# Routing stage reordered: attention half of the mixing product beside the group norm, gates folded into weights, placement lists made during expert 0's block

**Profile.** The page is one execution under the profiler, slowest core; times in us unless marked ns, Lnnn a source line. Parts: engine busy times, 40 slices in busy tenths (PEclk is TensorE's granted clock), DMA queues, the critical chain, the costliest instruction groups (busy, mean ns, idle before and its releaser), DMA issues. The chain is left out here.

```text
span 1876.5 us, 21937 instructions
## 1 busy us (share of the span) xinstructions
PE 1557.0 (83%) x8825; PEld 788.7 (42%) x8825; DVE 648.5 (35%) x1174; ACT 280.8 (15%) x514; POOL 165.2 (9%) x133
## 2 busy tenths in 40 slices
PE   2978809548874955999999999999999999999950
PEld 2756307347772443434333434444444444343310
DVE  5981796663344655111110111011011011101128
ACT  1323305523222010000000000000010010001001
POOL 1331000011113001000000000000000000000024
PEclk9989859869796966999999999999999999999985
DMA  9841960000002342998999999999999999998983
GB/s 348 298 163 42 216 179 1 6 19 3 3 3 89 138 145 89 373 403 323 357 418 418 371 357 418 427 418 388 412 388 374 406 389 370 418 386 320 424 314 129
DMA packets 99294, 504.00 MB, mean 269 GB/s; under 512 B 12616, under 2 KB 22517, under 8 KB 49845
## 3 DMA queue, kind: packets, MB, share of 16 engines
q1 hardware_dynamic: 81720, 464.01, 63.3%
q0 software_dynamic: 5808, 20.45, 3.1%
q10 hardware_dynamic: 11664, 18.12, 2.7%
HBM read 471.61 MB, written 30.93 MB: 268 GB/s over the span
## 5 line engine op out<-in xcount | busy, mean ns | idle before, releaser
L1657 PE MATMUL ps_big<-w_gu_raw,xT_big 128*128 128x512 f32 x704 | 310.2, 599 | 0.0
L1662 PE MATMUL ps_small<-w_gu_raw,xT_small 128*64 128x512 f32 x1088 | 242.3, 596 | 3.5 <-DMA w_gu_raw<-w_gu_dram 3.5
L1657 PEld LDWEIGHTS ps_big<-w_gu_raw,xT_big 128*128 128x128 f32 x704 | 132.6, 191 | 164.4 <-issue 162.8
L1887 DVE COPY hT_small<-ps_small 128x512 f32<-128x512 f32 x17 | 11.8, 692 | 476.4 <-PE ps_small L1652 476.4
L1668 PE MATMUL ps_y<-w_out_sb,hT_big 128*128 128x512 f32 x352 | 156.3, 597 | 0.0
L1662 PEld LDWEIGHTS ps_small<-w_gu_raw,xT_small 128*64 128x64 f32 x1088 | 74.6, 137 | 149.6 <-issue 138.4
L1675 PE MATMUL ps_y<-w_out_sb,hT_small 128*64 128x512 f32 x544 | 121.5, 596 | 3.4 <-DMA w_out_sb<-w_dn_dram 3.4
L1908 DVE TENSOR_SCALAR cat_tm<-ps_small 128x512 f32<-128x512 f32 x17 | 11.8, 692 | 318.9 <-PE ps_small L1662 318.9
L1662 PE MATMUL ps_big<-w_gu_raw,xT_big 128*64 128x512 f32 x448 | 99.2, 595 | 0.0
L1668 PEld LDWEIGHTS ps_y<-w_out_sb,hT_big 128*128 128x128 f32 x352 | 65.1, 190 | 78.0 <-issue 77.7
L1803 ACT ACTIVATE cat_tm<-cat_tm 128x1024 f32<-128x1024 f32 (+1 forms) x18 | 16.0, 890 | 454.2 <-DVE cat_tm L1895 454.2
(11 more groups left out here) (381 smaller groups left out, 1973.5 us busy)
## 6 DMA issues: line engine op xcount, KB each, us to landing
w_gu_raw<-w_gu_dram SPq DMA_DIRECT2D x256, 1024.0 KB, 12.8
w_out_sb<-w_dn_dram SPq DMA_DIRECT2D x128, 1024.0 KB, 13.0
w_out_sb<-w_ada_dram SPq DMA_DIRECT2D x48, 512.0 KB, 6.6
y_dram<-cat_tm SPq DMA_DIRECT2D x56, 256.0 KB, 4.9
y_dram<-modb ACTq DMA_DIRECT2D x11, 512.0 KB, 7.6
w_in_sb<-w_in_dram ACTq DMA_DIRECT2D x5, 1024.0 KB, 8.9
y_dram<-y_small ACTq DMA_DIRECT2D x34, 128.0 KB, 7.1
w_out_sb<-w_out_dram SPq DMA_DIRECT2D x1, 4096.0 KB, 16.2
```

The costliest lines, as they stand in the source:

```text
L1657: last = pe.matmul(ps[:, q, :], xT[:, n, :], wg[n][:, q * 512:(q + 1) * 512], start=False, stop=(n == NG - 1))
L1662: last = pe.matmul(ps[HB * (q % 2):HB * (q % 2) + HB, q // 2, :], xT[:, n, 0:HB], wg[n][:, q * 512:(q + 1) * 512], start=False, stop=(n == ...
L1887: v.tensor_copy(hT_s[:, :], hT_s_ps).then_inc(hs_ready, 1)
```

**Old kernel.**

- time, median of 3: 1885.17 us (1884.62 to 1885.64)
- profiled execution: time / span: 1878.43 us / 1876.5 us
- PE / PEld / DVE / ACT / POOL busy: 83% / 42% / 35% / 15% / 9%
- granted TensorE clock, whole span: 0.913 of full speed

**Computes.**

```python
o = ((o - mu) * rsqrt(var + GN_EPS)) * ln_w + ln_b          # group norm over 8 heads of 64
o_rwkv = (o + sum(r * k * r_k) * v) * g                       # bonus, then gate
mix = concatenate([o_rwkv, o_dsa]) @ w_out                    # 512 x 1024 @ 1024 x 1024
x = layernorm(alpha * x + (1 + gt1) * mix, ln1_g, ln1_b)
u = x * (1 + sc2) + sh2
logits = u @ w_router + b_router                              # 32 experts, top 4, softmax
for each block of rows (one expert):                          # tokens grouped by expert
    gu = u[tok] @ w_gu[e] + b_gu[e]                           # 1024 -> 2048
    h = (clip(up) + 1) * gate * sigmoid(1.702 * gate)
    out = h @ w_dn[e] + b_dn[e]                               # 1024 -> 1024
x = layernorm(alpha * x + (1 + gt2) * sum(gates * out), ln2_g, ln2_b)
```

**Patch.**

- Scan no longer does the group norm. At its start VectorE adds 1 to the gate row, makes `v * bonus + ln_b` in four tiles and has it stored to DRAM with the sigmoid of the gate; in each of the four rounds it multiplies two of the eight parts of `w_out` by the gate row.
- Route loads these back, does the group norm on VectorE and ScalarE alone, and issues the attention half of the product (columns 512 to 1023) for three tiles between the gate products. The layer norm's modulation is folded into its rows.
- Route makes only the list of the tokens of expert 0 (`ids_first`); counts are taken with BF16 zeros and ones. The other lists, and the preparation of the biases, are made by VectorE in the experts' stage while PE multiplies expert 0's block, whose bias rows are then added in float32.
- Copies of the experts' results out of PSUM move from ScalarE to VectorE, where they are multiplied by the second gate row.
- Finish issues sixteen gathers with no buffer to wait for, sums the four rows and `alpha * x` on PE in PSUM, and does the layer norm on VectorE in fewer passes.

```diff
@@ scan, vector
+            v.tensor_scalar(gate1, gate1, 1.0, None, ALU.add).then_inc(gate1_ready, 1)
+            for i in range(NT):
+                v.tensor_tensor(vb[:, i, :].rearrange("p (a b) -> p a b", b=C), sh.v_tm[:, i, :].rearrange("p (a b) -> p a b", b=C),
+                                sh.bonus[:, i, :].rearrange("p (a b) -> p a b", b=1).broadcast_to([P, HEADS, C]), ALU.mult).then_inc(bonus_step, 1)
+            v.wait_ge(sw_in, 16)
+            for i in range(NT):
+                v.wait_ge(bonus_step, i + 1)
+                v.tensor_tensor(vb[:, i, :], vb[:, i, :], lnb[:, :], ALU.add).then_inc(vb_ready, 1)
...
+                for c in (2 * r, 2 * r + 1):
+                    v.tensor_tensor(sh.w_out[:, c, :], sh.w_out[:, c, :], gate1, ALU.mult).then_inc(w_scaled, 1)
@@ route, sync: the first loads
+            sp.dma_start(lnw, io["rwkv_ln_w"].broadcast_to([P, D_GROUP])).then_inc(gn_in, 16)
+            sp.dma_start(vb, sh.vb_dram[:, :].rearrange("p (a n) -> p a n", n=D_GROUP)).then_inc(gn_in, 16)
+            sp.dma_start(g2, io["rwkv_g2"][0]).then_inc(gn_in, 16)
+            sp.dma_start(gate_sig, sh.gate_dram[:, :]).then_inc(gn_in, 16)
...
             for n in range(EARLY):
+                if n == 5:
+                    sp.wait_ge(gate_free, NT)
@@ route, tensor: attended(i, q) is four matmuls of one tile, scanned(i) the other eight
+            attended(0, 0)
+            pe.wait_ge(gn_in, 64)
+            gate(0)
+            attended(0, 1)
+            attended(1, 0)
+            gate(1)
+            attended(1, 1)
+            turn_scan(0)
+            attended(2, 0)
+            gate(2)
+            attended(2, 1)
+            turn_scan(1)
+            scanned(0)
+            gate(3)
+            turn_scan(2)
+            scanned(1)
+            turn_scan(3)
+            scanned(2)
+            pe.wait_ge(half_ready, NT)
+            turn(0)
+            pe.wait_ge(x_taken, 1)
+            attended(3, 0)
+            pe.wait_ge(x_taken, 2)
+            pe.wait_ge(rw_in, 64)
+            logits(0)
+            turn(1)
+            attended(3, 1)
+            logits(1)
+            turn(2)
+            scanned(3)
+            logits(2)
+            turn(3)
+            logits(3).then_inc(logits_done, 1)
@@ route, vector: one tile of the layer norm
-                ln1(v.tensor_scalar(x, x, st[:, i, 12:13], st[:, i, 15:16], ALU.subtract, ALU.mult))
-                ln1(v.tensor_tensor(x, x, ln[:, 0, :], ALU.mult))
-                ln1(v.tensor_tensor(x, x, ln[:, 1, :], ALU.add))
...
+                v.scalar_tensor_tensor(u2[:, i % 2, :], x, mean, scale2, ALU.subtract, ALU.mult).then_inc(centred, 1)
...
+                v.scalar_tensor_tensor(u2[:, i % 2, :], u2[:, i % 2, :], rstd, shift2, ALU.mult, ALU.add).then_inc(u2_ready, 1)
+                v.scalar_tensor_tensor(x, x, mean, ln[:, 0, :], ALU.subtract, ALU.mult).then_inc(x_ready, 1)
...
+                v.scalar_tensor_tensor(x, x, rstd, ln[:, 1, :], ALU.mult, ALU.add)
@@ experts, tensor: the first block
+            def gate_first():
+                pe.wait_ge(sh.expert_bias_in, 192)
+                for q in range(4):
+                    if q == 2:
+                        pe.wait_ge(xb_ready, 1)
+                    pe.matmul(ps_b[:, q, :], sh.const("ones")[0:1, :], sh.bias_raw[0:1, q * 512:(q + 1) * 512], start=True, stop=False)
+                for n in range(NG):
+                    pe.wait_ge(g_in[n], 16)
+                    last = gate_full(ps_b, xT_b, n)
...
+                    if n == 0:
+                        pe.wait_ge(picks_ready, 1)
+                        pe.matmul(ps_y[0:1, 0, 0:BLOCKS], sh.const("own")[0:N_EXP, 0:1], sh.chooses[0:N_EXP, :], start=True, stop=True).then_inc(at_done, 1)
+                    if n in (2, 3):
+                        for k in range((n - 2) * 8, (n - 1) * 8):
+                            pe.wait_ge(hot_ready, k + 1)
+                            pe.matmul(ps_y[:, 1, 0:UNITS], Qh[:, k % 8, :], Rh[:, k % 8, :], start=(k == 0), stop=(k == NR - 1)).then_inc(ids_done, 1)
@@ finish, gpsimd and tensor
+            for n in range(NY):
+                i, j = divmod(n, 4)
+                pool.indirect_dma_start(yk[:, n, :], None, sh.y_dram, bass.IndirectOffsetOnAxis(ap=sh.rows_q[:, i, j:j + 1], axis=0)).then_inc(y_in[i], 16)
...
+            for i in range(NT):
+                pe.wait_ge(y_in[i], 64)
+                for q in range(2):
+                    for j in range(4):
+                        last = pe.matmul(total[32 * j:32 * j + 32, 2 * i + q, :], sh.weigh[:, 4 * i + j, :], yk[:, 4 * i + j, q * 512:(q + 1) * 512],
+                                         start=False, stop=True)
+                    last.then_inc(sum_done, 1)
```

More of the change, by code:

```diff
@@ L1013, in _ @@
                 last.then_inc(carry_done, 1)
[L1014 to L1019, removed]
         @block.scalar
@@ L1135, in _, with along @@
                 last.then_inc(carry_added, 1)
[L1137 to L1169, removed]
+def along(ap, n, at):
+    if at == 1:
+        return ap.rearrange("p (a m) -> p a m", a=1).broadcast_to([P, n, ap.shape[1]])
+    return ap.rearrange("p (m a) -> p m a", a=1).broadcast_to([P, ap.shape[1], n])
 def route(nc, io, sh):
-    NR = NT * TOP_E
     with ExitStack() as ctx:
@@ L1210, in route @@
-        sem = sh.sem
+        chosen_exact = e(nc.sbuf_tensor("chosen_01", [P, NT, N_EXP], BF16))
+        before_exact = e(nc.sbuf_tensor("before_01", [P, P], BF16))
+        ones_exact = e(nc.sbuf_tensor("ones_01", [P, P], BF16))
+        tmp = e(nc.sbuf_tensor("chosen_pairs", [P, 2, NT, N_EXP], F32))
+        Qf = e(nc.sbuf_tensor("slot_hot_first", [P, NT, P], F32))
+        first_two = [e(nc.psum_tensor(f"route_bank{n}", [P, 512], F32)) for n in range(2)]
+        mixed = e(nc.psum_tensor("route_mix", [P, 6, 512], F32))
@@ L1255, in _, with accumulator, attended, gate @@
             ident = sh.const("ident")
-            for j in range(KC):
-                if j >= 2:
-                    pe.wait_ge(catT_ready, j - 1)
-                for i in range(NT):
-                    last = pe.transpose(bank[j % 2][:, i * P:(i + 1) * P], sh.cat[:, i, j * P:(j + 1) * P], ident)
-                last.then_inc(cat_turned, 1)
-            pe.wait_ge(rw_in, 64)
-            pe.wait_ge(catT_ready, KC)
+            HALF = KC // 2
+            def accumulator(i, q):
+                return bank[2 + 2 * (i % 3) + q][:, :]
+            def attended(i, q):
+                for j in range(HALF, KC):
+                    pe.matmul(accumulator(i, q), catT[:, j, i * P:(i + 1) * P], sh.w_out[:, j, q * 512:(q + 1) * 512], start=(j == HALF), stop=False)
+            def gate(i):
+                if i:
+                    pe.wait_ge(gate_free, i)
+                pe.matmul(bank[0][:, :], gate_sig[:, i * P:(i + 1) * P], g2, start=True, stop=True).then_inc(gate_done, 1)
+            def turn_scan(i):
+                pe.wait_ge(gate_free, i + 1)
+                if i:
+                    pe.wait_ge(half_ready, i)
+                for j in range(HALF):
+                    last = pe.transpose(bank[1][:, j * P:(j + 1) * P], sh.cat[:, i, j * P:(j + 1) * P], ident)
+                last.then_inc(half_turned, 1)
+            def scanned(i):
+                pe.wait_ge(half_ready, i + 1)
+                for q in range(2):
+                    for j in range(HALF):
+                        last = pe.matmul(accumulator(i, q), catT[:, j, i * P:(i + 1) * P], sh.w_out[:, j, q * 512:(q + 1) * 512], start=False, stop=(j == HALF - 1))
+                last.then_inc(mix_done, 1)
             def turn(i):
@@ L1275, in logits @@
                 for j in range(KC):
-                    last = pe.matmul(bank[0][:, i * N_EXP:(i + 1) * N_EXP], u2T[:, j, i * P:(i + 1) * P], wr[:, j, :], start=(j == 0), stop=(j == KC - 1))
+                    last = pe.matmul(bank[4][:, i * N_EXP:(i + 1) * N_EXP], u2T[:, j, i * P:(i + 1) * P], wr[:, j, :], start=(j == 0), stop=(j == KC - 1))
                 return last
-            for i in range(NT):
-                if i >= 2:
-                    pe.wait_ge(gated, 2 * (i - 1))
-                for q in range(2):
-                    for j in range(KC):
-                        last = pe.matmul(bank[2 + 2 * (i % 2) + q][:, :], catT[:, j, i * P:(i + 1) * P], sh.w_out[:, j, q * 512:(q + 1) * 512],
-                                         start=(j == 0), stop=(j == KC - 1))
-                    last.then_inc(mix_done, 1)
-                if i >= 2:
-                    logits(i - 2)
-                if i:
-                    turn(i - 1)
@@ L1291, in _ @@
-            logits(NT - 2)
-            turn(NT - 1)
-            logits(NT - 1).then_inc(logits_done, 1)
+            for j in range(HALF, KC):
+                if j >= HALF + 2:
+                    pe.wait_ge(catT_ready, j - HALF - 1)
+                for i in range(NT):
```

(114 more changed lines are left out.)

399 lines of the change are left out of this document (208 added, 191 removed).

**Forecast.** Bounds: VectorE and PE chains from scan to the first expert block, PE with the weight stream close behind in the expert stage, VectorE and GpSimd in finish. Savings of 45 us in front and 24 in finish, 69, gave 1816 us, range 1804 to 1832.

**After the run.** New time over old: 0.9629, so faster.

| | before | after |
|---|---|---|
| time, median | 1885.16 us (1884.62 to 1885.64) | 1814.33 us (1813.76 to 1818.38) |
| ratio | | 0.9629, 95% interval 0.9612 to 0.9646 |
| profiled execution: time / span | 1878.43 / 1876.5 us | 1814.41 / 1812.6 us |
| PE / DVE / POOL busy in the span | 83% / 35% / 9% | 87% / 36% / 7% |

The kernel is 70.8 us faster, 3.7%. The two spans differ by 63.9 us only. The table counts from one event to the next, so that it can be seen where they differ.

The account below looks back on a forecast made before the run.

Parts of the forecast that it names:

- The logits were to come 23 us earlier: Routing stage: attention halves under the group norm and shorter layer norm tiles end the logits near 657 us instead of 679.8.
- the forecast counted 21 us for them: Routing stage: three attention halves of the mixing product, 6.9 us per half tile, 21 us, go under the group norm.
- From the logits to the first gate product the forecast was 24 us instead of 54: Before expert 0: of 54 us, nearly all lists and biases, top four, counts, one list, gather, turn and copy stay, 24 us.
- The forecast's two steps, 23 and 30 us: Front: logits near 657 instead of 679.8 us, then 24 instead of 54 us to the first gate matmul; 52 us earlier.
- The absolute forecast of the first gate product, 681 us: Start of the expert stage: the first gate matmul starts near 681 us, 52 us earlier.
- 2 us were to be given back at scan's start: Scan's start: nine VectorE passes of 0.69 us against 5.33 us idle time, plus a load, cost 2 us.
- 5 us were to be given back for PE's waits: Expert 0's block: PE waits for the lists a few times and for the small block's turn, costing 5 us.
- The last stage was to lose 24 us: Finish, 62 us from the first gather: the 7.84 us triple sum goes to PE, gathers set the pace, 24 us saved.
- The forecast's 26 us to the last landing: Finish: sixteen gathers at 1.25 us each and 6 us of landing set the pace, to 1841 on the old clock.
- its 11 us behind it: Finish: after the last gather has landed, 11 us follow to the end.
- The danger named: Expert stage: TensorE granted 0.92 instead of 1.00, 1081 us grow by 94, kernel 1910 us; slower by over 0.2%: chance 0.02.

**Why the prediction was right, and which steps of it were off.**

- The forecast was 1816 us, in a range of 1804 to 1832, and the kernel took 1814.33 us, 70.8 us less than before where 69 were forecast. The main cause is that three pieces of work left a serial path: the making of the placement lists and biases ahead of the first expert block, three halves of the mixing product behind the group norm, and the weighted sums of the last stage on VectorE. Put back one at a time they cost 23.2 us (1837.49 us), 18.8 us (1833.11 us) and 19.2 us (1833.49 us); the last would be 24 with four passes of 1.23 us that this run left out. Together that is 66 of the 70.8 us; no run put back the rest, of which the shorter tail of the last layer norm tile is 4.5 us by the traces.
- The logits were to come 23 us earlier, for the attention halves under the norm and fewer passes in a layer norm tile. Counted from scan's end they come 25.1 us earlier (88.28 us instead of 113.35). Moving the attention halves back behind the norm made the last tile's product 17.7 us later, where the forecast counted 21 us for them; PE bounds the stage, and some 2 of the 17.7 us are its clock, which was granted at 0.50 between the gate products without the halves and at 1.00 with them. From the last tile's product to the logits it went from 16.8 us (663.00 to 679.80) to 12.3 (651.04 to 663.38), because fewer passes stand ahead of the router's input: some were dropped, and those of `x` itself now come behind it.
- From the logits to the first gate product the forecast was 24 us instead of 54, and 24.7 was measured. With PE made to wait for the lists and the biases, the first gate product came 38.2 us after the stage's start instead of 9.0, and the kernel took 1837.49 us. But that the sum is so close is luck in part. It named the top four, counts, a list, a gather, a turn and a copy; measured, the top four, counts and list take 8.9 us to the gather's issue, 6.8 pass to the next stage and the turn takes 1.9, which is 17.6. The other 7.1 us are expert 0's four float32 bias products ahead of its weights, which the forecast did not name (the copy, 1.0 us, lies beside them); the counts, in BF16, took 0.5 us instead of 6.2. The forecast's two steps, 23 and 30 us, also add up to 53 us, and it counted 52. The absolute forecast of the first gate product, 681 us, was off: it came at 688.08, because in that execution scan had already ended 8.65 us late.
- A step that was off: 2 us were to be given back at scan's start for nine more VectorE passes and a load. It was 0.1 to 0.3 us (from VectorE's last piece ahead of scan to scan's end 170.1 and 170.4 us, or 172.8 and 172.9, in executions of like clock). The passes follow each other every 0.62 us, not every 0.69, so they take 5.6 us and fill the idle time of 5.33 us almost exactly. Only in the profile with the last stage of before put back, where the passes waited 0.93 us for the load, did the first piece of scan behind them come about 2 us later, as forecast.
- In expert 0's block 5 us were to be given back for PE's waits, and 5.4 were, but mostly not for the reason named. No idle time stands ahead of the list products. There are 17 of them, of which 16 had stood in PE's idle time before and one is new; they take 4.4 us of the block (0.2, 2.5 and 1.7), of which some 0.8 are VectorE's pace. The small block's turn, no longer between the weights, takes 0.9 us more than it did.
- The last stage was to lose 24 us and lost 24.3 (61.7 to 37.4). The forecast named the sum that left VectorE and the gathers as the new pace, and both held. More gather buffers alone changed nothing (1883.63 us, ratio 0.999), so it was VectorE's stage before; now each sum on PE waits for its gathers. The forecast's 26 us to the last landing were 27.5 (8.8 us of landing instead of 6), and its 11 us behind it were 9.9. In the old stage VectorE's passes were stretched by 10.0 us beside GpSimd's; when GpSimd's two passes per tile were given to VectorE, the sums of 7.84 us fell to 3.9 and the stage to 57.1 us, a net 4.6. No run splits the 24 us further into the end of that contention and work that left VectorE. The Trainium skill, in "SBUF — State Buffer", section "SBUF: two separate sides", states that a VectorE operation with two SBUF inputs and a GpSimd operation that reads SBUF lock each other out for whole instructions. The trace agrees: three sums of two SBUF inputs take 7.84 us beside GpSimd's passes and 3.92 alone. In the new stage GpSimd only issues gathers, and VectorE's last passes, which have two SBUF inputs as well, take 1.41 to 1.42 us for two in every tile.
- The danger named, a granted clock of 0.92 in the expert stage, did not come: it stayed at 1.00 from 800 us to the first gather, and from the second block to that gather it is 1020.5 us after 1019.8. No run shows 0.92 there, so the 94 us of that case stay untested.
- That the total fits within 2 us says little by itself: the kernel before ran from 1877.07 to 1888.78 us on one chip.

**What to carry to other kernels.**

Look at what the first block of a long stage really needs. Here it was one list of 128 tokens; everything else could be made while PE worked on that block for 34 us, and every microsecond of the start was kept by the 1020 us behind it, although the weight stream was nearly full. Where PE has no gap, waits of VectorE beside it are free (8.15 us of them cost nothing here): reorder for PE. A helper engine that reads the same memory can cost more than it carries: with six passes on GpSimd the stage of before took 61.7 us, with the same passes on VectorE 57.1.

**What the runs showed of the hardware that was not expected.**

- The same code took 8.4 us more up to the end of scan in one execution than in another (574.89 against 566.45 us), and the seven profiles of both codes spread from 566.45 to 578.12. In the late ones PE's first product behind a load in the stage ahead of scan came 1.3 to 2.0 us later, PE then ran at half clock for some of its short pieces (at 356 and 360 us a product took 2.08 us instead of 1.12), and the first 24 us of scan had a granted clock of 0.53 (near 1.2 GHz) instead of 0.84. Differences of two traces have to be counted from an event behind such a stretch.
- PE's granted clock in the routing stage went with the order of its work: 1.00 where the attention halves filled the time between the gate products (588 to 607 us, PE without a gap), 0.50 where they did not (589 to 608.4 us, with idle times of 2.15 to 2.28 us between the gate products). The first attention half behind the second stretch took 9.20 us instead of 7.03.
- The next stage began only when the gather had landed. With the gather issued at 672.26 us PE, VectorE and GpSimd began the next stage at 679.05 to 679.10, and in the three other profiles of the changed code 7.1, 7.1 and 8.6 us after the issue. Before, the gather lay under the lists and the boundary took 0.5 us. So VectorE stood idle for 7.7 us with the lists still to make. Whether the boundary waits for the gather is not shown: loads of bias rows that SyncE had issued landed at the same time, at 678 us, and no run separates the two.
- The four bias products over one row in float32 took 7.19 us, where four over 64 rows in the reduced form took 2.07 us before, both at a granted clock of 0.50. The Trainium skill, in "TensorE: Matmul & The Clock Gate", section "Why this matters for your kernels", states that a product over 32 rows takes the time of one over 128; the trace agrees in kind, one row saves nothing: the weight loads of these products start 0.85 us apart, and so do those of the first float32 products over 128 rows in the last stage (1775.86 and 1776.71 us). The counts went the other way: 14 products of zeros and ones took 6.2 us in float32 (684.46 to 690.64) and 0.5 in BF16 (668.12 to 668.66), again both at 0.50.
